# Splitting the first two MLP up products by token tile in a two-block transformer kernel

## The chip, the cores and the metric

The kernel runs on one core of one Trainium2 chip. The metric is the device time of one execution in microseconds (us), as the median of three runs. One further execution was recorded by the hardware profiler; durations and start times come from that execution, counted from the start of its span.

## The reference, cut to what matters

256 tokens of width 1024 in float32 go through two blocks. The first block has a windowed attention with a pooling mixer and a layer that gathers experts; the second has an attention and a recurrent branch, and an MLP. The change touches the seam between the second block's output projection and its MLP:

```python
h = h + rms_norm_2(merged @ w_out, attn_post_norm)
u = rms_norm_2(h, mlp_pre_norm)
m = jnp.square(jax.nn.relu(u @ w_mlp_up)) @ w_mlp_down     # 1024 -> 4096 -> 1024
h = h + rms_norm_2(m, mlp_post_norm)
```

## The kernel before, in words

**Numbers in two parts.** Nearly every product with a weight is a sum of three matmuls. A float32 value is kept as a rounded part and a rest, both of type fp32r, and `matmul3` (line 1639) adds high x high, high x low and low x high in PSUM. A weight tile of 128 x 1024 comes by DMA into `ring`, ScalarE (ACT) writes its high part (`split_hi`, line 541) and GpSimd (POOL) its low part (`split_lo`, line 437). The first two MLP weight tiles have homes of their own, `extra_hl` and `pq_hl`, so that they can be split ahead of time; the others use the four places of `w_hl`.

**Token tiles.** The 256 tokens are two tiles of 128, t = 0 and t = 1. `x` holds tokens in rows. `xT` holds the same transposed, features in rows and the 256 tokens in columns, in two parts.

**Output projection.** The sums of `w_out` stand in PSUM banks 4 and 5 (tile 0) and 6 and 7 (tile 1), one bank per half of 512 columns. For the last four weight tiles `row_products_by_tile` (line 1694) first does all products of tile 0 (24 matmuls of 512 columns), then the first half of tile 1 (12 matmuls), then its second half (12 matmuls), so that tile 0's norm can run beside tile 1's products.

**The seam.** For each tile ACT squares and sums the two halves (`first_sums`, `second_sums`, lines 958 and 962), VectorE (DVE) multiplies each half by the gain (`gained`, line 1575) and adds the scaled result to `x` (`new_x`, line 1584). Then TensorE transposes eight blocks of `x` (`transposes(3, t)`, line 1617). The MLP's norm isn't applied here: its scale goes through the MLP and is put right at the end. ACT copies each transposed block, multiplied by a gain column, into the high part of `xT` (`evac_xT`, line 554), and DVE computes the low part (`evac_xT`, line 1047). ACT and DVE take the 16 blocks in the order: blocks 0 to 3 of tile 0, 0 to 3 of tile 1, 4 to 7 of tile 0, 4 to 7 of tile 1.

**The first MLP products.** An up product is 24 matmuls (8 chunks of three), each with a 128 x 128 piece of the weight as the stationary operand and all 256 tokens as the moving one. The first two, m = 0 and 1, are interleaved in two halves of the chunks, as the order of `xT` allows: chunks 0 to 3 of m = 0, of m = 1, then chunks 4 to 7 of m = 0, of m = 1. A product with m = 2 or more waits until the result of m - 2 has gone through ACT (relu), DVE (square), ACT and DVE again (`hid_done`).

**What orders the work.** There is no scheduler; every engine's queue is the order of the code, and semaphores carry the dependences. An engine does nothing behind an instruction that waits. `keep_busy` (line 1861) issues matmuls whose result nobody reads, where TensorE would stand idle.

Of the kernel before, what the change touches and what calls it, by code (L numbers as in the profile page):

```python
# [31 lines left out]
P = 128  # L32
SEQ = 256
NT = SEQ // P
D = 1024
NC_ = D // P
# [40 lines left out]
W_BA, W_BL, W_OUT2, W_MLP, W_END = 90, 98, 106, 114, 178  # L77
# [3 lines left out]
F_BA, F_BL, F_UP = 82, 90, 98  # L81

C_N1, C_PS, C_AP, C_CW, C_CB, C_BA, C_BI, C_LAM, C_MP, C_QG, C_N2, C_END = 0, 8, 12, 20, 52, 60, 68, 76, 84, 92, 94, 102
# [49 lines left out]
def build(nc, A, out):  # L133
    ctx = ExitStack()
    with ctx:
# [8 lines left out]
        def banks(b, n=1):  # L144
            return ps[:, b:b + n, :].rearrange("p b n -> p (b n)")
# [7 lines left out]
        xT = sb("xT", [P, 2, NC_, SEQ], F32R)  # L153
# [126 lines left out]
        w_used, w_hi, w_lo, rgw_ld = map(sem, ("w_used", "w_hi", "w_lo", "rgw_ld"))  # L280
# [7 lines left out]
        xn_done, tr_done, xT_act, xT_dve = map(sem, ("xn_done", "tr_done", "xT_act", "xT_dve"))  # L288
# [4 lines left out]
        rg_done, proj_evac, gated_evac = map(sem, ("rg_done", "proj_evac", "gated_evac"))  # L293
# [207 lines left out]
        def _(act):  # L501
# [52 lines left out]
            def evac_xT(k, t, gain, chunks=range(NC_)):  # L554

                for c in chunks:
                    if c % 4 == 0:
                        act.wait_ge(tr_done, 4 * k + 2 * t + c // 4 + 1)
                    i = act.activation(xT[:, 0, c, t * P:(t + 1) * P],  # L559
                                       tr_banks(k, t)[:, c * P:(c + 1) * P], ACT.Identity,  # L560
                                       scale=1.0 if gain is None else cols[:, gain + c:gain + c + 1])
                    if c % 4 == 3:
                        i.then_inc(xT_act, 1)
# [33 lines left out]
            for t in range(NT):  # L597
                act.wait_ge(inv_done, norm_at(0, t) + 1)
                for half in range(2):
                    i = act.activation(v1[:, t, :, half, :], banks(6 + t)[:, P:2 * P].rearrange("p (k d) -> p k d", d=HD),  # L600
                                       ACT.Identity, scale=rinv[:, t:t + 1])
# [356 lines left out]
            def first_sums(n, t):  # L958
                act.wait_ge(sums_done, 3 + 3 * n + 2 * t + 1)
                first_half_square(3 + n, t, banks(4 + 2 * t))  # L960

            def second_sums(n, t, last):
                if t == 0:
                    act.wait_ge(sums_done, 3 + 3 * n + 2)
                else:
                    act.wait_ge(w_used, last)
                second_half_square(t, banks(5 + 2 * t))
                square_root(3 + n, t)
# [13 lines left out]
            first_sums(0, 0)  # L982
            second_sums(0, 0, W_OUT2 + 8)
            first_sums(0, 1)
            second_sums(0, 1, W_OUT2 + 8)
            for chunks in (range(4), range(4, 8)):
                for t in range(NT):
                    evac_xT(3, t, C_MP, chunks)
            split_hi(W_MLP + 2)
            act.dma_start(row_gain[:], A["mlp_post"].broadcast_to([P, D])).then_inc(row_ld, 16)  # L990
            def mlp_turn(i):
# [30 lines left out]
        def _(dve):  # L1022
# [24 lines left out]
            def evac_xT(k, t, gain, chunks=range(NC_)):  # L1047

                for c in chunks:
                    if c % 4 == 0:  # L1050
                        dve.wait_ge(xT_act, 4 * k + (2 * t + c // 4 if k < 3 else 2 * (c // 4) + t) + 1)
                    src = tr_banks(k, t)[:, c * P:(c + 1) * P]
                    i = dve.scalar_tensor_tensor(out=xT[:, 1, c, t * P:(t + 1) * P], in0=src,  # L1053
                                                 scalar=1.0 if gain is None else cols[:, gain + c:gain + c + 1],
                                                 in1=xT[:, 0, c, t * P:(t + 1) * P].bitcast(F32),
                                                 op0=ALU.mult, op1=ALU.subtract)
                    if c % 4 == 3:
                        i.then_inc(xT_dve, 1)
# [516 lines left out]
            def gained(r, n, t, half):  # L1575

                if half == 0:
                    dve.wait_ge(part_sq, part_at(r, t) + 1)
                else:
                    dve.wait_ge(sq_done, norm_at(r, t) + 1)  # L1580
                sums = banks(4 + 2 * t + half)
                dve.tensor_tensor(sums, sums, row_gain[:, HALVES[half]], ALU.mult).then_inc(gained_done, 1)
# [9 lines left out]
            for half in range(2):  # L1592
                gained(3, 0, 0, half)
            new_x(3, 0, 0)
            for half in range(2):
                gained(3, 0, 1, half)
            new_x(3, 0, 1)
            for chunks in (range(4), range(4, 8)):
                for t in range(NT):
                    evac_xT(3, t, C_MP, chunks)  # L1600
            with dve.Fori(0, 4) as i:
                for m in range(8):
                    up = banks((F_UP + m) % 2)[:, 0:SEQ]
# [12 lines left out]
        def _(pe):  # L1616
            def transposes(k, t):

                for c in range(NC_):
                    if c % 4 == 0 and k == 1:  # L1620
                        pe.wait_ge(mix_added, 2 * t + c // 4 + 1)
                    elif c % 4 == 0 and k == 3:
                        pe.wait_ge(post_step, 2 * t + c // 4 + 1)
                    elif c % 4 == 0 and k == 0:
                        pe.wait_ge(x_half if t == 0 and c == 0 else x_ld[t], 16)
                    elif c % 4 == 0:
                        pe.wait_ge(xn_done, xn_at(k, t, c // 4))
                    src = xn if k == 2 else x
                    i = pe.transpose(tr_banks(k, t)[:, c * P:(c + 1) * P],
                                     src[:, t, c * P:(c + 1) * P], ident[:])  # L1630
                    if c % 4 == 3:
                        i.then_inc(tr_done, 1)

            def weight(n, turn=None):

                pe.wait_ge(w_lo, n + 1 if turn is None else turn * 8 + (n + 1))
                return split_pair(n)

            def matmul3(dst, lhs, rhs, start, stop):


                pe.matmul(dst, lhs[0], rhs[0], start=start, stop=False)  # L1642
                pe.matmul(dst, lhs[0], rhs[1], start=False, stop=False)  # L1643
                return pe.matmul(dst, lhs[1], rhs[0], start=False, stop=stop)  # L1644

            def parts(pair, *where):
                return [pair[(slice(None), k) + where] for k in range(2)]

            def product(f, n, rhs, wait, turn=None, chunks=range(NC_)):

                w = weight(n, turn)
                wait()
                for c in chunks:
                    i = matmul3(banks(f % 2)[:, 0:SEQ], parts(w, c), rhs(c),
                                c == 0, c == NC_ - 1)

                if c == NC_ - 1:
                    i.then_inc(w_used, 1)
# [3 lines left out]
            def fresh_xTc(k):  # L1662

                def chunk(c):
                    if c % 2 == 0:
                        pe.wait_ge(xT_dve, 4 * k + (2 + c // 4 + 1 if k == 2 else 2 * (c // 4) + 2))
                    return xTc(c)
                return chunk

# [21 lines left out]
                    i = row_half(w, lhs, t, half, first, last)  # L1691
                return i

            def row_products_by_tile(weights, lhs, ready):

                for n, (w_at, chunk) in enumerate(weights):
                    ready(chunk)
                    w = weight(w_at)
                    for half in range(2):
                        i = row_half(w, lhs(chunk, 0), 0, half, False, n == len(weights) - 1)  # L1700
                        if n == len(weights) - 1:
                            i.then_inc(sums_done, 1)
                for half in range(2):
                    for n, (w_at, chunk) in enumerate(weights):
                        i = row_half(weight(w_at), lhs(chunk, 1), 1, half, False, n == len(weights) - 1)
                        if half == 1:
                            i.then_inc(w_used, 1)
                    if half == 0:
                        i.then_inc(sums_done, 1)

# [150 lines left out]
            def keep_busy(count, bank):  # L1861
                for _ in range(count):
                    pe.matmul(banks(bank)[:, 0:SEQ], ident[:], causal[:], start=True, stop=True)
# [203 lines left out]
            def merged(c):  # L2067
                pe.wait_ge(merged_done, 3 * c + 3)

            row_products_by_tile([(W_OUT2 + c, c) for c in range(4, 8)], rows_of_yT, merged)  # L2070
            transposes(3, 0)
            keep_busy(1, 0)
            transposes(3, 1)
            keep_busy(2, 0)
            for chunks in (range(0, 4), range(4, NC_)):
                for m in range(2):
                    product(F_UP + m, W_MLP + m, fresh_xTc(3),
                            lambda: pe.wait_ge(proj_evac, F_UP + m - 17), chunks=chunks)
            for i in range(4):
                turn = W_MLP + 16 * i  # L2080
                for m in range(0 if i else 2, 8):
# [108 lines left out]
```

## Time and profile before

| | |
|---|---|
| median of 3 runs | 1190.92 us (1190.57 to 1191.09) |
| profiled execution, its own time | 1191.53 us |
| its span | 1189.6 us |
| TensorE (PE) busy | 1055.7 us, 89% of the span |
| ScalarE (ACT) busy | 534.8 us, 45% |
| VectorE (DVE) busy | 649.4 us, 55% |
| GpSimd (POOL) busy | 687.8 us, 58% |
| chain that ended last | PE 54%, DMA 30%, DVE 7%, ACT 5% |

The profiled execution took 0.61 us longer than the median. PE is TensorE's matmul stream and PEld its weight loads, which overlap it. Consecutive matmuls overlap too: a row's duration is the latency of one, and what a matmul costs in a stream is the distance from its start to the next one's. In a timeline row, `ps<-xT,extra_hl` names the result first, then the moving operand, then the stationary one. A float32 matmul shows as two matmuls in the trace (two passes); one in fp32r and a transpose show as one.

### The profile page before, as it was taken

The numbers are of one execution on the slowest core, as the hardware profiler recorded it, in microseconds if no ns is written. First come the engines' busy times: TensorE is split into PE (matmuls) and PEld (weight loads), VectorE is DVE, ScalarE is ACT, GpSimd is POOL, SyncE is SP. The second block draws the span as 40 slices with busy tenths as digits, with TensorE's granted clock in tenths as the row PEclk, the third lists the DMA queues.
The fourth block names the chain that finished last, engine by engine and source line by source line (L and its number), as shares of the span: only waits on it lengthen the run. The fifth ranks groups of instructions, "written<-read, shape, count | busy, mean of one in ns | idle before, by whom it ended". The sixth has DMA issues, their size and how long they took to land.

```text
span 1189.6 us, 15224 instructions
## 1 busy us (share of the span) xinstructions
PE 1055.7 (89%) x5038; PEld 727.4 (61%) x5038; DVE 649.4 (55%) x1435; ACT 534.8 (45%) x1305; POOL 687.8 (58%) x431
## 2 busy tenths in 40 slices
PE   8997988889898877877777778999999999999998
PEld 7874544445454322322222224999999997998996
DVE  2577788877586575784765447323455543110212
ACT  6866434433422323323223235546666436554554
POOL 5834454344445433444344333985797886988885
PEclk9999999999999999899999999999999999999999
DMA  8779999999999999999999997763445554656553
GB/s 272 266 274 423 405 421 420 421 422 420 422 420 420 422 421 420 385 422 422 421 422 421 418 421 291 244 226 115 150 160 167 180 179 158 196 179 202 184 179 105
DMA packets 66532, 372.29 MB, mean 313 GB/s; under 512 B 7672, under 2 KB 8800, under 8 KB 33632
## 3 DMA queue, kind: packets, MB, share of 16 engines
q0 software_dynamic: 37152, 268.45, 54.5%
q1 hardware_dynamic: 26800, 97.02, 24.4%
q10 hardware_dynamic: 2512, 5.94, 1.5%
q8 instruction: 40, 0.66, 0.2%
q14 instruction: 28, 0.23, 0.1%
HBM read 369.80 MB, written 1.06 MB: 312 GB/s over the span
## 4 chain that ended last, share of the span: by engine, by line
PE 54%; DMA 30%; DVE 7%; ACT 5%; issue 3%; POOL 1%; ACTq 0%; DVEq 0%; POOLq 0%
DMA arena<-in_peer_uv,idx_all 30%; PE ps L1642 13%; PE ps L1946 12%; PE ps L1643 12%; PE ps L1644 12%; DVE arena L1415 3%; DVE arena L1546 1%; PE ps L2007 1%; ACT prob L774 1%; ACT wts L768 1%; ACT gel L761 1%; ACT xT L559 1%; POOL arena L461 0%; PE ps L1767 0%; PE ps L2022 0%
## 5 line engine op out<-in xcount | busy, mean ns | idle before, releaser
L1946 PE MATMUL ps<-arena,prob 128*128 128x512 f32 x1024 | 476.1, 611 | 118.5 <-ACT prob L774 118.5
L461 POOL DMA_INDIRECT arena<-in_peer_uv,idx_all x254 | 277.8, 1094 | 375.1 <-PE ps L1946 337.1
L1946 PEld LDWEIGHTS ps<-arena,prob 128*128 128x128 f32 x1024 | 188.7, 193 | 390.2 <-ACT prob L774 198.7
L445 POOL TENSOR_TENSOR w_hl<-ring,w_hl 128x1024 fp32r<-128x1024 f32 x146 | 365.9, 2518 | 105.4 <-ACT w_hl L552 104.7
L1415 DVE CUSTOM_DVE_ANT_0 arena<-arena,xn 128x1024 f32<-128x1024 f32 x256 | 312.0, 1224 | 191.4 <-DMA arena<-in_peer_uv,idx_all 189.0
L1642 PE MATMUL ps<-xT,w_hl 128*128 128x256 f32 x760 | 218.0, 287 | 1.7 <-DVE xT L1053 0.6
L1644 PE MATMUL ps<-xT,w_hl 128*128 128x256 f32 x760 | 215.2, 283 | 0.0
L1643 PE MATMUL ps<-xT,w_hl 128*128 128x256 f32 x760 | 215.2, 283 | 0.0
L761 ACT ACTIVATE gel<-acts 128x2 f32<-128x2 f32 (+1 forms) x130 | 26.5, 204 | 401.8 <-DVE acts L1415 401.3
L552 ACT ACTIVATE w_hl<-ring 128x1024 fp32r<-128x1024 f32 x157 | 165.4, 1058 | 84.7 <-PE ps L1644 80.1
L1642 PEld LDWEIGHTS ps<-xT,w_hl 128*128 128x128 f32 x760 | 145.9, 192 | 3.6 <-issue 2.0
L1643 PEld LDWEIGHTS ps<-xT,w_hl 128*128 128x128 f32 x760 | 145.9, 192 | 0.5 <-issue 0.5
L1644 PEld LDWEIGHTS ps<-xT,w_hl 128*128 128x128 f32 x760 | 145.9, 192 | 0.0
L774 ACT ACTIVATE prob<-ident,wts 128x128 f32<-128x128 f32 x252 | 85.5, 386 | 0.0
L1605 DVE TENSOR_TENSOR ps<-ps,arena 128x256 f32<-128x256 f32 x32 | 13.8, 432 | 116.4 <-ACT arena L999 116.4
L1642 PE MATMUL ps<-w_hl,yT 128*128 128x512 f32 x176 | 68.7, 390 | 0.0
L1643 PE MATMUL ps<-w_hl,yT 128*128 128x512 f32 x176 | 68.6, 390 | 0.0
L1644 PE MATMUL ps<-w_hl,yT 128*128 128x512 f32 x176 | 68.5, 389 | 0.0
L768 ACT ACTIVATE wts<-gel,gates 128x1 f32<-128x1 f32 x252 | 60.4, 286 | 11.7
L1642 PEld LDWEIGHTS ps<-w_hl,yT 128*128 128x128 f32 x176 | 33.1, 188 | 7.1 <-issue 0.4
L1644 PEld LDWEIGHTS ps<-w_hl,yT 128*128 128x128 f32 x176 | 33.0, 188 | 6.9
L1643 PEld LDWEIGHTS ps<-w_hl,yT 128*128 128x128 f32 x176 | 33.1, 188 | 6.5
(311 smaller groups left out, 1183.5 us busy)
## 6 DMA issues: line engine op xcount, KB each, us to landing
ring<-in_weights SPq DMA_DIRECT2D x174, 512.0 KB, 3.5
arena<-in_peer_uv,idx_all POOLq DMA_INDIRECT x254, 12.5
held<-in_weights SPq DMA_DIRECT2D x4, 512.0 KB, 6.7
arena<-in_rg_weights ACTq DMA_DIRECT2D x1, 2048.0 KB, 9.4
bias<-rel_scratch ACTq DMA_DIRECT2D x1, 1024.0 KB, 9.9
arena<-in_subkeys SPq DMA_DIRECT2D x1, 1024.0 KB, 6.7
out_x<-x ACTq DMA_DIRECT2D x4, 256.0 KB, 2.1
arena<-in_band SPq DMA_DIRECT2D x1, 768.0 KB, 6.9
```

What stands on the lines that cost most here:

```text
L445: pool.tensor_tensor(pair[:, 1], raw(n), pair[:, 0].bitcast(F32), ALU.subtract).then_inc(w_lo, 1)
L461: pool.indirect_dma_start(uv_slot(n), None, A["peer_uv"], bass.IndirectOffsetOnAxis(idx_all[:, h, c:c + 1], 0))\
L552: act.activation(split_pair(n)[:, 0], raw(n), ACT.Identity).then_inc(w_hi, 1)
L761: act.activation(gel[:, turn_cols(n, count)], acts[:, turn_cols(n, count)], ACT.Gelu).then_inc(gel_done, 1)
L768: act.activation(wts[:, turn_cols(m, 1)], gel[:, turn_cols(m, 1)], ACT.Identity, scale=gates[:, h % 2, m % SLOTS:m % SLOTS + 1]).then_inc( ...
L774: act.activation(diag[:, m % GRING, :], ident[:], ACT.Identity, scale=wts[:, turn_cols(m, 1)]).then_inc(diag_made, 1)
L1415: dve.tensor_tensor_reduce(u, u, xn[:, c // TOPK, :], 1.0, 0.0, ALU.mult, ALU.add, acts[:, turn_cols(n, 1)]).then_inc(dots_done, 1)
L1605: dve.tensor_tensor(up, up, hid[:, m, :], ALU.mult).then_inc(hid_sq, 1)
L1642: pe.matmul(dst, lhs[0], rhs[0], start=start, stop=False)
L1643: pe.matmul(dst, lhs[0], rhs[1], start=False, stop=False)
L1644: return pe.matmul(dst, lhs[1], rhs[0], start=False, stop=stop)
L1946: j = pe.matmul(banks(2 + 2 * t + half), diag[:, n % GRING, :], uv_slot(n)[:, D + half * 512:D + (half + 1) * 512], start=(h == 0 and c % ...
```

## The change

Tile 0's transposes move from behind the output projection into it: they now stand in the middle of tile 1's second half, after six of its 12 matmuls. ACT's and DVE's work on tile 0's eight blocks moves ahead of the second half of tile 1's norm. The first two up products are no longer done for all 256 tokens: all of tile 0 first (both m, all chunks, 128 columns each), then the transposes of tile 1, then all of tile 1. The weights and the arithmetic are the same.

```diff
             first_sums(0, 1)
+            evac_xT(3, 0, C_MP)
             second_sums(0, 1, W_OUT2 + 8)
-            for chunks in (range(4), range(4, 8)):
-                for t in range(NT):
-                    evac_xT(3, t, C_MP, chunks)
+            evac_xT(3, 1, C_MP)
             split_hi(W_MLP + 2)
...
             new_x(3, 0, 0)
-            for half in range(2):
-                gained(3, 0, 1, half)
+            gained(3, 0, 1, 0)
+            evac_xT(3, 0, C_MP)
+            gained(3, 0, 1, 1)
             new_x(3, 0, 1)
-            for chunks in (range(4), range(4, 8)):
-                for t in range(NT):
-                    evac_xT(3, t, C_MP, chunks)
+            evac_xT(3, 1, C_MP)
...
-            def row_products_by_tile(weights, lhs, ready):
+            def row_products_by_tile(weights, lhs, ready, late=lambda: None):
...
                             i.then_inc(w_used, 1)
+                        if half == 1 and n == len(weights) // 2 - 1:
+                            late()
...
-            row_products_by_tile([(W_OUT2 + c, c) for c in range(4, 8)], rows_of_yT, merged)
-            transposes(3, 0)
+            row_products_by_tile([(W_OUT2 + c, c) for c in range(4, 8)], rows_of_yT, merged,
+                                 lambda: transposes(3, 0))
+
+            def first_up(m, t, chunks):
+
+                w = weight(W_MLP + m)
+                at = slice(t * P, (t + 1) * P)
+                pe.wait_ge(proj_evac, F_UP + m - 17)
+                for c in chunks:
+                    if c % 4 == 0:
+                        pe.wait_ge(xT_dve, 4 * 3 + 2 * t + c // 4 + 1)
+                    i = matmul3(banks(m)[:, at], parts(w, c), parts(xT, c, at), c == 0, c == NC_ - 1)
+                if t == NT - 1 and c == NC_ - 1:
+                    i.then_inc(w_used, 1)
+
             keep_busy(1, 0)
-            transposes(3, 1)
-            keep_busy(2, 0)
-            for chunks in (range(0, 4), range(4, NC_)):
-                for m in range(2):
-                    product(F_UP + m, W_MLP + m, fresh_xTc(3),
-                            lambda: pe.wait_ge(proj_evac, F_UP + m - 17), chunks=chunks)
+            for t in range(NT):
+                if t == 1:
+                    transposes(3, 1)
+                    keep_busy(2, 2)
+                for chunks in (range(0, 4), range(4, NC_)):
+                    for m in range(2):
+                        first_up(m, t, chunks)
```

TensorE at the seam before: the output projection's last matmuls (moving `w_hl`, stationary `yT`), both tiles' transposes (`ident,x`), the matmuls that nobody reads (`causal,ident`), and the first up product (`xT,extra_hl`).

```order
L1642 MATMUL ps<-w_hl,yT 128x512
L1643 MATMUL ps<-w_hl,yT 128x512
L1644 MATMUL ps<-w_hl,yT 128x512
L1629 MATMUL ps<-ident,x 128x128 x8
L1863 MATMUL ps<-causal,ident 128x256
L1629 MATMUL ps<-ident,x 128x128 x8
L1863 MATMUL ps<-causal,ident 128x256 x2
L1642 MATMUL ps<-xT,extra_hl 128x256
```

The same place in the changed kernel, whose lines stand two lower in this part of the code:

```order
L1642 MATMUL ps<-w_hl,yT 128x512
L1627 MATMUL ps<-ident,x 128x128 x8
L1640 MATMUL ps<-w_hl,yT 128x512
L1641 MATMUL ps<-w_hl,yT 128x512
L1642 MATMUL ps<-w_hl,yT 128x512
L1640 MATMUL ps<-w_hl,yT 128x512
L1641 MATMUL ps<-w_hl,yT 128x512
L1642 MATMUL ps<-w_hl,yT 128x512
L1863 MATMUL ps<-causal,ident 128x256
L1640 MATMUL ps<-xT,extra_hl 128x128
```

and, 48 matmuls further on, where tile 0's part of the two products ends (`pq_hl` is the weight of m = 1):

```order
L1642 MATMUL ps<-xT,pq_hl 128x128
L1627 MATMUL ps<-ident,x 128x128 x8
L1863 MATMUL ps<-causal,ident 128x256 x2
L1640 MATMUL ps<-xT,extra_hl 128x128
L1641 MATMUL ps<-xT,extra_hl 128x128
```

Tile 0's eight transposes now have six matmuls of the output projection behind them, and tile 1's have the 48 matmuls of tile 0's products ahead of them. Instead of 48 matmuls of 256 columns there are 96 of 128.

VectorE at the seam before, where `ps<-ps,row_gain` is `gained`, `x<-ps,rinv,x` is `new_x` and `xT<-ps,cols,xT` the low part of `xT`:

```order
L1582 TENSOR_TENSOR ps<-ps,row_gain 128x512 x2
L1026 RECIPROCAL rinv<-root 128x1
L1588 SCALAR_TENSOR_TENSOR x<-ps,rinv,x 128x512 x2
L1582 TENSOR_TENSOR ps<-ps,row_gain 128x512 x2
L1026 RECIPROCAL rinv<-root 128x1
L1588 SCALAR_TENSOR_TENSOR x<-ps,rinv,x 128x512 x2
L1053 SCALAR_TENSOR_TENSOR xT<-ps,cols,xT 128x128 x16
```

and in the changed kernel:

```order
L1581 TENSOR_TENSOR ps<-ps,row_gain 128x512 x2
L1025 RECIPROCAL rinv<-root 128x1
L1587 SCALAR_TENSOR_TENSOR x<-ps,rinv,x 128x512 x2
L1581 TENSOR_TENSOR ps<-ps,row_gain 128x512
L1052 SCALAR_TENSOR_TENSOR xT<-ps,cols,xT 128x128 x8
L1581 TENSOR_TENSOR ps<-ps,row_gain 128x512
L1025 RECIPROCAL rinv<-root 128x1
L1587 SCALAR_TENSOR_TENSOR x<-ps,rinv,x 128x512 x2
L1052 SCALAR_TENSOR_TENSOR xT<-ps,cols,xT 128x128 x8
```

Eight of the 16 blocks moved ahead of `gained` for tile 1's second half. ACT's queue moved in the same way: eight of its copies now stand ahead of the square of that half.

## Rows read from the trace of the kernel before

**Rows 1.** Busy time by stretch; columns PE, PEld, DVE, ACT, POOL, clock, DMA, GB/s.

```profile
998.20:1003.90 5.70, 3.68 (x24) 2.62 (x22) 4.52 (x14) 4.50 (x17) 0.00 (x0) 1.00 0.20 68
1010.30:1180.00 169.70, 169.69 (x1087) 155.25 (x1088) 27.54 (x64) 88.31 (x137) 143.69 (x61) 1.00 0.55 179
```

**Rows 2.** Chain that ended last, at the seam; start, duration, engine and line.

```profile
999.11 0.70 DVE ps L1582
...
1000.72 0.67 PE ps L1629 x4
1001.41 0.69 ACT xT L559 x3
...
1002.59 1.14 DVE xT L1053 x4
...
1003.86 0.36 PE ps L1642
```

**Rows 3.** Timeline of PE across the seam; start, duration, line, operands, idle before.

```profile
995.47 0.39 PE L1642 MATMUL ps<-w_hl,yT 128*128 128x512 f32 x1
...
996.83 0.39 PE L1642 MATMUL ps<-w_hl,yT 128*128 128x512 f32 x1
...
998.19 1.03 PE L1629 MATMUL ps<-ident,x 128*128 128x128 f32 x8
999.06 0.60 PE L1863 MATMUL ps<-causal,ident 128*128 128x256 f32 x2
...
1001.87 1.03 PE L1863 MATMUL ps<-causal,ident 128*128 128x256 f32 x4
...
1006.80 0.28 PE L1642 MATMUL ps<-xT,extra_hl 128*128 128x256 f32 x1
...
1008.12 0.28 PE L1644 MATMUL ps<-xT,extra_hl 128*128 128x256 f32 x1
...
1010.32 0.36 PE L1642 MATMUL ps<-xT,w_hl 128*128 128x256 f32 x1 [0.47 <-DVE yT L1045]
```

**Rows 4.** Timeline of ACT at the seam.

```profile
996.38 0.29 ACT L534 ACTIVATE part_eps<-part_ssq,eps_col 128x1 f32<-128x1 f32 x1
998.39 0.60 ACT L539 ACTIVATE xn<-ps 128x512 f32<-128x512 f32 x1 [1.71 <-PE ps L1644]
...
1002.17 2.44 ACT L559 ACTIVATE xT<-ps,cols 128x128 fp32r<-128x128 f32 x9
1004.42 2.09 ACT L552 ACTIVATE w_hl<-ring 128x1024 fp32r<-128x1024 f32 x2
```

**Rows 5.** Timeline of DVE at the seam.

```profile
994.68 1.41 DVE L1588 SCALAR_TENSOR_TENSOR x<-ps,rinv,x 128x512 f32<-128x512 f32 x2
996.38 0.70 DVE L1582 TENSOR_TENSOR ps<-ps,row_gain 128x512 f32<-128x512 f32 x1 [0.30 <-ACT xn L532]
...
1002.59 3.19 DVE L1053 SCALAR_TENSOR_TENSOR xT<-ps,cols,xT 128x128 fp32r<-128x128 f32 x12 [0.23 <-ACT xT L559]
```

**Rows 6.** Timeline of PE in the attention, matmuls of 128 columns.

```profile
900.68 0.61 PE L2046 MATMUL ps<-arena,xn 128*128 128x128 f32 x4
901.12 0.39 PE L2046 MATMUL ps<-bias,xn 128*128 128x128 f32 x2
901.35 0.61 PE L2046 MATMUL ps<-arena,xn 128*128 128x128 f32 x4
```

**Rows 7.** Weight loads: min/median/max by line; groups by line and form.

```profile
L1721 PEld LDWEIGHTS ps<-arena,rel_sb x2: 82/84/85, 7.0 to 7.0; 32*8 32x8 f32 x2
...
L1642 PEld LDWEIGHTS ps<-xT,extra_hl 128*128 128x128 f32 x40 | 7.7, 191 | 1.7 <-issue 1.3 <-DVE w_hl L1073 0.2
```

**Rows 8.** Timeline of POOL behind the seam.

```profile
1005.74 4.76 POOL L445 TENSOR_TENSOR w_hl<-ring,w_hl 128x1024 fp32r<-128x1024 f32 x2 [9.88 <-ACT w_hl L552]
```

More of the change, by code:

```diff
@@ L1050, in evac_xT @@
                     if c % 4 == 0:
-                        dve.wait_ge(xT_act, 4 * k + (2 * t + c // 4 if k < 3 else 2 * (c // 4) + t) + 1)
+                        dve.wait_ge(xT_act, 4 * k + 2 * t + c // 4 + 1)
                     src = tr_banks(k, t)[:, c * P:(c + 1) * P]
@@ L1665, in chunk @@
                     if c % 2 == 0:
-                        pe.wait_ge(xT_dve, 4 * k + (2 + c // 4 + 1 if k == 2 else 2 * (c // 4) + 2))
+                        pe.wait_ge(xT_dve, 4 * k + 2 + c // 4 + 1)
                     return xTc(c)
```

## The prediction

> **What bounds the kernel now.** I read the busy time by stretch first [rows 1]. Behind 1010.3 us TensorE is busy for 169.69 of 169.70 us, so whatever moves the start of the up product m = 2 moves the end by as much. Ahead of it, between 998.2 and 1003.9 us, TensorE is busy for 3.68 of 5.70 us. This seam is the only place that the change touches, and the question is when m = 2 starts; before, at 1010.32 us [rows 3].
>
> The chain of waits tells what the seam waits for [rows 2]: DVE's `gained` for tile 1's second half (999.11), tile 1's transposes (1000.72), ACT's copies (1001.41), DVE's low parts (1002.59), the first up product (1003.86). From the first transpose of tile 1 to the first up matmul this is 3.14 us. Then 36 matmuls of the two up products decide: 24 of chunks 0 to 3, and 12 of chunks 4 to 7 of m = 0. The timeline of TensorE shows 11 steps of 0.120 us from 1006.80 to 1008.12 [rows 3], so 36 x 0.120 = 4.32 us, up to 1008.18. The rest, 2.14 us to 1010.32, is the way of m = 0 through ACT, DVE, ACT and DVE, which m = 2 waits for. The change leaves the 3.14 and the 2.14 us as they are, so the new start is T + 3.14 + 36p + 2.14, where T is the start of tile 1's transposes and p the step of a matmul of 128 columns.
>
> **When tile 1's transposes can start: the way through x.** Tile 0's transposes now come after six of the 12 matmuls of tile 1's second half, at 996.83 [rows 3]. Both halves of tile 0's x are there: `new_x` ran from 994.68 for 1.41 us [rows 5]. ACT has finished the small step behind the first half's square by 996.67 [rows 4]. Its first copy follows a first transpose by 0.69 us [rows 2], at 997.52, and its eight copies at 0.27 us each (9 in 2.44 us, [rows 4]) last until 999.68; the square of the second half stands behind them and starts about 1.2 us later than the 998.39 of before. That also covers the 0.87 us by which the eight transposes delay the end of the sums (998.19 to 999.06, [rows 3]). DVE's first low part follows ACT's first copy by 1.18 us [rows 2], at 998.70; `gained` of the first half is done by then (996.38 + 0.70, [rows 5]). Eight low parts at 0.266 us (12 in 3.19 us, [rows 5]) last until 1000.83, and `gained` of the second half, which stands behind them, starts there and not at 999.11 [rows 2]: 1.72 us later. Tile 1's x is late by as much, and T is 1002.44 at the earliest instead of 1000.72.
>
> **The way through TensorE.** Before tile 1's transposes TensorE now has to do tile 0's 48 matmuls. They start 1.27 us after DVE's first low part [rows 2], at 999.97; TensorE is free by then (six matmuls of 0.227 us, three steps of which are 0.68, and the 0.87 us of transposes bring the projection's end to 999.06, two passes of `keep_busy` at some 0.22 us to 999.5; [rows 3]). Chunks 4 to 7 are ready at 1000.83, before TensorE gets to them at the p that I take. So T is the later of 1002.44 and 999.97 + 48p. Where the second one decides, the difference to before is (999.97 + 48p - 1000.72) + 36p - 4.32 = 84p - 5.07 us.
>
> **What p is.** No fp32r matmul of 128 columns stands in the trace, so this cost is bounded from rows. From below: a 512-column step is 0.227 us (995.47 to 996.83 in six, [rows 3]), a 256-column one 0.120; on that straight line 128 columns cost 0.067 us. From above: a float32 product of 128 columns takes two passes of 0.112 us each (six passes from 900.68 to 901.35, [rows 6]), so 0.223 us, if a short fp32r matmul should fall back to that. Between them lies the row that is nearest in shape: one float32 pass over 128 columns with a stationary operand of its own, 0.112 us [rows 6]. The transposes, of the same shape, step at 0.109 us (0.87 us for eight, [rows 3]). I see no 128 x 128 load followed by a matmul that is much faster. The weight loads say why: a load with 8 columns takes 84 ns, one with 128 columns 191 ns [rows 7], so 120 columns more cost 107 ns. At 256 columns this hides behind the matmul; at 128 columns a matmul streams for less time than the next load needs. I take p = 0.112, an estimate from these rows: halving the columns gives almost nothing back per matmul, while their number doubles.
>
> The page "TensorE: Matmul & The Clock Gate" of the Trainium skill states this in its section on LDWEIGHTS: a load takes its number of columns divided by 1.2 GHz, so 106.7 ns for 128, and its section on the weight path's modes leaves float32 out of the fast load. The trace agrees, with 107 ns for 120 columns. By its figure p = 0.107 and the sum would be +3.9 us.
>
> **The sum.** 48 x 0.112 = 5.38 us puts T at 1005.35: tile 1's x will have been ready for some 2.9 us, but its transposes stand in the queue behind tile 0's products. T is 4.63 us later than before; 36 steps of 0.112 instead of 0.120 give 0.29 us back. That is +4.34 us. What else moves is hidden. Tile 1's eight copies end 2.85 us after T (0.69 + 2.16), at 1008.2, and the splitting of the next weight follows them as it did at 1004.42 [rows 4]; POOL's low part for m = 2, about 2.4 us [rows 8], ends 1.3 + 2.4 us after that, at 1011.9, with m = 2 starting at 1014.7. If that cover were gone, each us would count in full. ACT's load of the MLP's gain row, which moves behind tile 1's copies, is wanted only at the end, some 170 us later. The two matmuls of `keep_busy` (1.03 us at 1001.87, [rows 3]) again fill time in which TensorE would wait for `xT`. Both stretches run at the granted clock of 1.00 [rows 1], the 2.4 GHz level, and the new idle time (about 0.5 us ahead of tile 0's products, 1.4 us ahead of tile 1's) isn't more than the 2.0 us that TensorE idles there now.
>
> Against its own time, 1191.53 us, the profiled execution would become 1195.9; the median of the runs is 0.61 us below it, so I predict 1195.3.
>
> **The rivals.**
> - The short matmul streams at its own rate and the load doesn't bound it, so the change isn't slower. Speaking for it: from 512 to 256 columns the step fell by nearly half [rows 3], and loads do overlap matmuls. Against it: every 128-column matmul with a load of its own steps at 0.109 or more [rows 3, 6]. At 0.067: T = 1003.19, +0.6 us, a median of 1191.5. The difference passes 2.4 us at p = 0.089; below this it is within what can be told, and it is zero at p = 0.060. It can't get far below zero: at 0.053, all fixed cost gone, T is 1002.53 and the sum -0.6 us.
> - Beside this rival stands the same page's section on the back-to-back gap: about 81 ns for sustained pairs of load and matmul with 128 columns. By that figure the sum would be +1.7 us, a median of 1192.7; no row here steps that fast.
> - Short fp32r matmuls fall to the float32 rate of 0.223 us. For it: all fp32r matmuls of the kernel before have 256 or 512 moving columns, so the trace can't exclude it. Against it: at 256 columns fp32r shows no sign of two passes. T = 1010.7, +13.7 us, 1204.6.
> - The change gains as the idle time suggests: TensorE idles for 2.0 us between 998.2 and 1003.9 [rows 1], and if tile 0's products filled it without delaying tile 1, about 2 us would go, 1189. Against it: the products can't begin before 999.97, and DVE alone delays tile 1's x by 1.72 us. It would take copies and low parts that begin well ahead of the times worked out above.
>
> **How the numbers follow.** Forecast 0.62, at p from 0.105 to 0.122, so 1194.7 to 1196.1; not slower by p below 0.09, 0.16; float32 rate, 0.18; a real gain, 0.04. A difference of 0.2%, 2.4 us, is about what a measurement of this kernel can tell from none. Faster 0.04; within, 0.16; slower 0.62 + 0.18 = 0.80. The range takes in both bounds of the unknown p, 1191.4 to 1204.8; the likeliest case's own range is 1194 to 1197.
>
> **What would show it.** In the profile of the changed kernel: the matmuls `xT,extra_hl` of 128 columns step at 0.11 us (near 0.07 or 0.22 one of the rivals is right); tile 1's transposes begin right behind tile 0's last product, without idle time ahead of them, and `new_x` of tile 1 ended some 2 us earlier; `gained` of tile 1's second half starts about 1.7 us later; m = 2 starts near 1014.7. If instead the transposes wait for x, or m = 2 waits for POOL, the steps above are wrong.

## The result, and the profile after

| | before | changed | ratio, 95% interval |
|---|---|---|---|
| median | 1190.82 us (4 runs) | 1198.98 us (4 runs, 1194.58 to 1200.67) | 1.0058 [1.0046, 1.0069] |
| profiled execution, own time | 1191.53 us | 1194.58 us | |
| PE busy | 1055.7 us | 1061.0 us | |
| same kernel, a second time | 1191.21 us (21 runs) | 1195.87 us (5 runs, 1194.74 to 1199.66) | 1.0039 [1.0026, 1.0053] |
| a third time | 1190.72 us (12 runs) | 1198.32 us (6 runs, 1194.96 to 1201.51) | 1.0055 [1.0037, 1.0073] |

Slower, and not by one amount: some executions lie 3.5 to 4.7 us above the median of before beside them, others 6.7 to 10.8. The first amount is the forecast one; the second needs the experiments. (The ratio in the last column isn't that of the two medians.)

The timeline of TensorE in the changed kernel's first profile answers to [rows 3]; line numbers are two lower than before.

```profile
995.68 1.03 PE L1627 MATMUL ps<-ident,x 128*128 128x128 f32 x8
...
998.77 0.30 PE L1640 MATMUL ps<-xT,extra_hl 128*128 128x128 f32 x1 [0.24 <-DVE xT L1052]
998.90 0.27 PE L1641 MATMUL ps<-xT,extra_hl 128*128 128x128 f32 x1
...
1004.04 0.28 PE L1642 MATMUL ps<-xT,pq_hl 128*128 128x128 f32 x1
1004.15 1.06 PE L1627 MATMUL ps<-ident,x 128*128 128x128 f32 x8
...
1007.26 0.30 PE L1640 MATMUL ps<-xT,extra_hl 128*128 128x128 f32 x1 [1.18 <-DVE xT L1052]
...
1013.37 0.35 PE L1640 MATMUL ps<-xT,w_hl 128*128 128x256 f32 x1 [0.57 <-DVE yT L1044]
```

Everything ahead of the seam ran 1.15 us earlier in this execution (995.68 instead of 996.83 at the seventh matmul of the last half), so times are compared from that mark. From it to m = 2 before took 13.49 us, and now 17.69: 4.20 us more. The 46 steps from 998.90 to 1004.04 are 0.1117 us each; tile 1's transposes start right behind tile 0's last product, without idle time.

DVE's timeline answers to [rows 5]:

```profile
997.50 2.16 DVE L1052 SCALAR_TENSOR_TENSOR xT<-ps,cols,xT 128x128 fp32r<-128x128 f32 x8 [1.56 <-ACT xT L559]
999.57 0.69 DVE L1581 TENSOR_TENSOR ps<-ps,row_gain 128x512 f32<-128x512 f32 x1
1000.17 0.15 DVE L1025 RECIPROCAL rinv<-root 128x1 f32<-128x1 f32 x1
1000.36 1.41 DVE L1587 SCALAR_TENSOR_TENSOR x<-ps,rinv,x 128x512 f32<-128x512 f32 x2
1005.99 2.16 DVE L1052 SCALAR_TENSOR_TENSOR xT<-ps,cols,xT 128x128 fp32r<-128x128 f32 x8 [4.22 <-ACT xT L559]
```

`gained` of tile 1's second half starts at 999.57 behind tile 0's eight low parts; from the mark that is 1.61 us later than before. Tile 1's x is complete at 1001.77, and its transposes start 2.4 us later. The busy time by stretch, with the length of the stretch first and then the columns of [rows 1]:

```profile
998.77:1004.15 5.38, 5.38 (x49) 5.38 (x49) 2.96 (x8) 0.59 (x3) 0.00 (x0) 1.00 0.00 2
1004.15:1013.37 9.22, 7.48 (x62) 6.93 (x62) 3.02 (x10) 5.43 (x13) 4.72 (x2) 1.00 0.33 108
```

In the first stretch TensorE is busy throughout, but so is its weight load (second busy number): 5.38 of 5.38 us. The clock is 1.00 in both, and the profiled execution is 3.05 us longer than before's: 4.20 in the seam, less the 1.15 us by which it came there earlier.

### The profile page after: what moved, and what is told of

Same layout as the page of the kernel before. It is cut to its first block, busy times and chain, and to the rows that moved or that the text cites. A ratio compares the mean times of both kernels' runs of the same rounds, so it can differ in the third digit from the quotient of the medians.

```text
span 1192.7 us, 15324 instructions
## 1 busy us (share of the span) xinstructions
PE 1061.0 (89%) x5086; PEld 732.5 (61%) x5086; DVE 651.8 (55%) x1435; ACT 534.6 (45%) x1305; POOL 686.8 (58%) x431
## 4 chain that ended last, share of the span: by engine, by line
PE 55%; DMA 29%; DVE 7%; ACT 5%; issue 3%; POOL 1%; DVEq 0%; ACTq 0%; POOLq 0%
DMA arena<-in_peer_uv,idx_all 29%; PE ps L1946 13%; PE ps L1640 13%; PE ps L1641 12%; PE ps L1642 12%; DVE arena L1414 3%; DVE arena L1545 1%; PE ps L2007 1%; ACT prob L774 1%; POOL arena L461 1%; ACT xT L559 1%; ACT wts L768 1%; ACT gel L761 1%; PE ps L1767 0%; PE ps L2022 0%
```

## The experiments

In all profiles "seam" is the time from the seventh matmul of the last output half to the first matmul of the MLP's down product (`w_hl,yT`): 30.83 us before, 35.03 in the changed kernel. Where that mark is no row of its own, it is the first transpose less 1.36 us (six matmuls).

| kernel | seam against before | timed against before, median | interval of the ratio |
|---|---|---|---|
| changed, second time | +8.17 us | +4.7 us | 1.0026 to 1.0053 |
| changed, third time | +8.2 us | +7.6 us | 1.0037 to 1.0073 |
| split_only | +3.83 us | +5.0 us | 1.0022 to 1.0050 |
| move_only | +1.53 us | +1.7 us | 1.0005 to 1.0023 |
| early_turn | +1.92 us | +2.5 us | 1.0011 to 1.0029 |
| half_load | -0.13 us | +0.1 us | 0.9995 to 1.0015 |
| narrow_run | +14.85 us | +15.8 us | 1.0110 to 1.0147 |
| filled | +4.2 us | +4.7 us | 1.0027 to 1.0054 |
| filled2 | +4.2 us | +4.4 us | 1.0024 to 1.0048 |
| emptied | +8.2 us | +9.4 us | 1.0063 to 1.0089 |
| pairs | -1.03 us | -0.8 us | 0.9984 to 1.0002 |
| pairs2 | -1.03 us | -0.5 us | 0.9986 to 1.0005 |

**again: the changed kernel a second time** (no edit).

> The changed kernel once more, unchanged. Its profiled execution was 3.05 us longer than that of before, but its three timed runs 7.7 to 9.5 us, at a mean granted clock of 0.985 to 0.989 instead of 0.991. Theory A (the seam costs a fixed 4.2 us by order and step; what is beyond comes from TensorE's clock in some stretch): the seam from the seventh last output matmul to m = 2 takes 17.7 us again, runs spread between 1194 and 1201 us, and longer runs have lower mean clocks. Theory B (the seam itself varies, a wait that is at times longer): the seam takes up to 22 us where the run is long, at the same clock.

Its profile fell on a long execution, 1199.66 us. Busy time by stretch, the clock in the third column from the end:

```profile
1004.00:1010.70 6.70, 5.52 (x46) 5.09 (x46) 2.16 (x8) 4.07 (x10) 1.49 (x1) 1.00 0.19 78
1010.70:1021.00 10.30, 10.30 (x51) 10.30 (x51) 1.72 (x4) 3.43 (x6) 7.55 (x4) 0.50 0.40 130
1021.00:1040.00 19.00, 19.00 (x143) 18.28 (x143) 5.14 (x12) 11.37 (x19) 14.05 (x7) 1.00 0.49 164
```

For 10.3 us the granted clock is 0.50, the 1.2 GHz level. The timeline shows where:

```profile
1008.36 0.30 PE L1640 MATMUL ps<-xT,extra_hl 128*128 128x128 f32 x1 [1.18 <-DVE xT L1052]
...
1010.62 0.28 PE L1642 MATMUL ps<-xT,pq_hl 128*128 128x128 f32 x1
...
1011.08 0.41 PE L1642 MATMUL ps<-xT,pq_hl 128*128 128x128 f32 x1
...
1016.20 0.41 PE L1642 MATMUL ps<-xT,pq_hl 128*128 128x128 f32 x1
1016.41 0.52 PE L1640 MATMUL ps<-xT,w_hl 128*128 128x256 f32 x1
```

The fall comes inside tile 1's narrow matmuls; the 24 steps from 1011.08 to 1016.20 take 0.213 us each. Up to 1010.62 the seam is the same as in the first profile, so theory B falls: no wait got longer. At the down product the seam is +8.17 us, of which the fall is 8.17 - 4.20 = 4.0 us (about half of it ahead of m = 2, which comes 19.63 us behind the mark, not 17.7). That is the second amount. Theory A's other sign, that longer runs have a lower mean clock, came out only in part: the run of 1197.88 us has 0.992, that of 1195.87 us 0.989. So not every long run need be one with a fall here.

**split_only.** Before, with the products split and nothing moved:

```diff
-            for chunks in (range(0, 4), range(4, NC_)):
-                for m in range(2):
-                    product(F_UP + m, W_MLP + m, fresh_xTc(3), ...
+            for t in range(NT):
+                for chunks in (range(0, 4), range(4, NC_)):
+                    for m in range(2):
+                        ...
+                        pe.wait_ge(xT_dve, 4 * 3 + 2 * (chunks[0] // 4) + t + 1)
+                        for c in chunks:
+                            i = matmul3(banks(m)[:, at], parts(w, c), parts(xT, c, at), ...
```

> Before, with only the first two products split: all of tile 0 (48 matmuls of 128 columns), then all of tile 1, behind both tiles' transposes; copies and low parts in before's order. Theory A: products can start about 1.1 us earlier than before (tile 0's chunks 0 to 3 are ready first), then 84 steps of 0.1115 us where 36 of 0.120 were: 9.37 - 4.32 - 1.11 = +3.9 us in the seam. If the narrow matmuls are also what lowers the clock, the timed runs are +8 us; if the moved transposes and copies are, they are +4 us. Rival (short matmuls are cheap, the loss came from tile 1's late transposes): +0 to +1 us.

+3.83 us in the seam, against +3.9 expected. The first narrow matmul starts 4.36 us behind the start of tile 0's transposes, from where it took 5.67 us before ([rows 2, 3]); the steps cost more than this gives back:

```profile
1000.20 1.03 PE L1629 MATMUL ps<-ident,x 128*128 128x128 f32 x8
...
1004.56 0.41 PE L1642 MATMUL ps<-xT,extra_hl 128*128 128x128 f32 x1
...
1016.15 0.36 PE L1642 MATMUL ps<-xT,w_hl 128*128 128x256 f32 x1 [0.57 <-DVE yT L1045]
```

The split alone is most of the loss, and the late transposes aren't needed for it. Its runs spread from 1193.99 to 1197.42 us, with a median nearer to the +4 us of no fall than to +8. The profile is that of the longest, and has a clock of 1.00 at the seam: of the 5.9 us by which it is longer than before's, 3.83 lie in the seam and 2.0 ahead of it. These come at the start of the span, where six matmul passes that take 1.56 us in before's profile

```profile
7.77 1.56 PE L1715 MATMUL ps<-causal,ident 128*128 128x256 f32 x6
```

take 2.93 here:

```profile
8.27 2.93 PE L1715 MATMUL ps<-causal,ident 128*128 128x256 f32 x6
```

**move_only.** The changed kernel with the products whole again:

```diff
-            for t in range(NT):
-                if t == 1: ...
-                for chunks in (range(0, 4), range(4, NC_)):
-                    for m in range(2):
-                        first_up(m, t, chunks)
+            transposes(3, 1)
+            keep_busy(2, 0)
+            for chunks in (range(0, 4), range(4, NC_)):
+                for m in range(2):
+                    pe.wait_ge(xT_dve, 4 * 3 + 2 + chunks[0] // 4 + 1)
+                    product(F_UP + m, W_MLP + m, xTc, ...
```

> The changed kernel with tile 0's transposes, copies and low parts moved as there, but the first two products for all 256 tokens at once, behind both tiles' transposes. Theory A: only the way through x is left, tile 1's second-half gain waits for eight low parts: +1.6 us, as in the changed kernel's trace, where that half's gain started 1.6 us later. If the move is what lowers the clock, the timed runs are some 4 us above that; if the narrow matmuls are, they are not. Rival (the move costs nothing, as ACT and DVE idle there): 0 us or below.

```profile
996.56 1.03 PE L1627 MATMUL ps<-ident,x 128*128 128x128 f32 x8
...
1002.05 1.31 PE L1627 MATMUL ps<-ident,x 128*128 128x128 f32 x8 [2.65 <-DVE x L1587]
...
1005.10 0.39 PE L1640 MATMUL ps<-xT,extra_hl 128*128 128x256 f32 x1 [0.87 <-DVE xT L1052]
...
1011.57 0.36 PE L1640 MATMUL ps<-xT,w_hl 128*128 128x256 f32 x1 [0.47 <-DVE yT L1044]
```

Tile 1's transposes start 5.49 us behind the mark; before it was 3.89. The way through x alone costs 1.53 us. TensorE idles 2.65 us here ahead of tile 1's transposes and 0.87 us ahead of the whole products, and the 11 runs lie within 1 us (1192.55 to 1193.49): nothing like a clock fall. The two parts make 3.83 + 1.53 = 5.4 us, the change 4.2: there the delay of x is hidden behind tile 0's products. The 0.4 us that remain beyond split_only's 3.83 weren't taken apart.

**early_turn.** Tile 1's transposes between tile 0's two halves:

```diff
             for t in range(NT):
-                if t == 1:
-                    transposes(3, 1)
-                    keep_busy(2, 2)
                 for chunks in (range(0, 4), range(4, NC_)):
+                    if t == 0 and chunks[0] == 4:
+                        transposes(3, 1)
```

> The changed kernel with tile 1's transposes between tile 0's chunks 0 to 3 and 4 to 7, and the two matmuls that nobody reads left out. Theory A (tile 1's x was ready 2.6 us before its transposes could start, because 48 narrow matmuls stood ahead): with 24 ahead the transposes start at about 24 x 0.1115 = 2.7 us behind tile 0's first matmul, tile 1's products start when tile 0's end, the seam is +2.1 us against before, 2.1 us better than the changed kernel. Rival (the queue position doesn't matter, ACT and DVE decide): as the changed kernel, +4.2 us.

```profile
1002.95 1.06 PE L1627 MATMUL ps<-ident,x 128*128 128x128 f32 x8
1003.77 0.30 PE L1640 MATMUL ps<-xT,extra_hl 128*128 128x128 f32 x1
...
1012.57 0.36 PE L1640 MATMUL ps<-xT,w_hl 128*128 128x256 f32 x1 [0.57 <-DVE yT L1044]
```

No idle time is left ahead of tile 1's products, and the seam is +1.92 us (expected +2.1): the place in the queue was worth 2.3 us. It is still slower than before; the 96 narrow steps remain.

**half_load.** The stationary operand of the narrow matmuls cut to 64 columns, which leaves out half of the features of those two products:

```diff
-                    i = matmul3(banks(m)[:, at], parts(w, c), parts(xT, c, at), ...
+                    i = matmul3(banks(m)[0:64, at], [v[:, 0:64] for v in parts(w, c)], parts(xT, c, at), ...
```

> The changed kernel, but the first two products' narrow matmuls take only 64 of the 128 weight columns as their stationary operand, so half of those two products' features are left out. The matmuls still stream 128 columns each. Theory A (a step of 0.1115 us is the time of one 128-column load, the stream itself is shorter): with half the load the step falls to about 0.067 us (the line through 0.227 at 512 and 0.120 at 256 columns), tile 1's transposes start 2.1 us earlier, and the seam is +0.6 us against before instead of +4.2. Rival (a short fp32r matmul streams at half rate, whatever its load): the step stays at 0.11 us and the seam at +4.2 us.

```profile
1000.17 0.22 PE L1640 MATMUL ps<-xT,pq_hl 128*64 128x128 f32 x1
...
1000.89 0.22 PE L1640 MATMUL ps<-xT,extra_hl 128*64 128x128 f32 x1
```

Twelve steps in 0.72 us: 0.060 each, with the same 128 moving columns as the 0.1117 before. So 128 moving columns need no more than 0.060 us to stream, the load sets the step of a narrow matmul, and the rival (half rate for short fp32r matmuls) falls. The edit halves the rows of the result too, but these can't be what sets the step: a matmul of 256 columns writes twice as much as a narrow one in 0.120 us. The step was expected at 0.067 us and the seam at +0.6; the seam is -0.13 us, at the step for which the prediction's formula gave zero.

**narrow_run.** Before, with the products m = 2 to 7 split by tile in the same way, far from the seam (each product first for tile 0, then for tile 1; the code is like that of split_only).

> Before, with the up products m = 2 to 7 of the first MLP turn done tile by tile in matmuls of 128 columns, where TensorE has no idle time between them; the seam is as before. By steps alone: six products of 48 x 0.1115 = 5.35 us instead of 2.88, +14.8 us. Theory N (the clock fell in a run of the changed kernel because narrow matmuls run for long): the granted clock falls to 0.50 in this stretch of 32 us, the step becomes 0.214 us, as at 1011 us in that run, and the loss is 25 us or more. Rival G (it fell because of the idle 1.2 us ahead of tile 1's products): the clock stays at 1.00 and the loss is +14.8 us.

```profile
1011.88:1044.00 32.12, 32.12 (x288) 32.12 (x288) 5.15 (x12) 10.52 (x19) 16.71 (x8) 1.00 0.36 125
```

288 steps in 32.1 us are 0.1115 us each, and +14.85 us in the seam up to the down product (+14.8 expected). The clock stays at 1.00: narrow matmuls without idle time don't bring it down in this profile. There are two runs of this kernel and one profile.

**filled and filled2.** The idle time ahead of tile 1's products filled:

```diff
-                    keep_busy(2, 2)
+                    keep_busy(5, 2)
```

> The changed kernel with six more passes of matmuls that nobody reads behind tile 1's transposes, 1.3 us, so that TensorE isn't idle ahead of tile 1's products (1.18 us idle before). The seam stays at +4.2 us. Rival G (idle time brings the clock down): no run loses it, all runs lie within 1 us of +4.2 us. Theory N (the narrow matmuls do): runs still spread by up to 5 us, as with the changed kernel (1194.7 to 1199.7).

> The changed kernel with TensorE kept busy up to tile 1's products, a second time: +4.2 to +4.7 us in all runs. Theory G: no run at +8 us; theory N: as many of them as the changed kernel has.

```profile
1005.80 2.32 PE L1863 MATMUL ps<-causal,ident 128*128 128x256 f32 x10
1008.02 0.30 PE L1640 MATMUL ps<-xT,extra_hl 128*128 128x128 f32 x1
```

This is the second one's timeline: no idle time ahead of tile 1's products, where 0.24 us remain ahead of tile 0's. Both profiles have the clock at 1.00 behind the seam. The 11 runs of the two go from 1194.51 to 1197.44 us, where the changed kernel beside the second went to 1201.51.

**emptied and again2.** The seam without any matmuls that nobody reads, and the changed kernel beside it:

```diff
-            keep_busy(1, 0)
...
-                    keep_busy(2, 2)
```

> The changed kernel without the matmuls that nobody reads at the seam, so that TensorE idles 0.6 to 0.7 us ahead of tile 0's products and about 2 us ahead of tile 1's. At full clock nothing moves: +4.2 us in the seam, about +4.7 us timed. Theory G (idle time around the narrow matmuls brings the clock down): the granted clock falls behind the seam more often than with the changed kernel, in most runs, each then 4 us longer or more, so a median of +8 us. Theory N (a chance event that has nothing to do with the idle time): as the changed kernel beside it.

> The changed kernel a third time, beside the two others of this call: +4.7 us in most runs; in some, 4 us more, with a granted clock of 0.50 for some 10 us behind the seam where the profile catches one.

```profile
1007.33 0.30 PE L1640 MATMUL ps<-xT,extra_hl 128*128 128x128 f32 x1 [2.05 <-DVE xT L1052]
```

The busy time by stretch of the same execution:

```profile
1009.00:1010.00 1.00, 1.00 (x10) 1.00 (x9) 0.00 (x0) 0.00 (x0) 1.00 (x1) 0.86 0.00 0
1010.00:1019.00 9.00, 9.00 (x44) 9.00 (x44) 1.71 (x4) 3.42 (x6) 6.17 (x4) 0.50 0.38 118
```

That is emptied: TensorE idles 2.05 us ahead of tile 1's products, then a clock of 0.50 for about 10 us. All five runs are long, 1198.63 to 1201.26, and the seam is +8.2 us. The changed kernel beside it has both kinds of run (1194.96 and 1195.37; 1198.20 to 1201.51), and its profile shows a fall too:

```profile
1008.90:1019.00 10.10, 10.10 (x49) 10.10 (x49) 1.71 (x4) 3.42 (x6) 6.77 (x4) 0.50 0.33 105
```

Theory G holds in this form: more idle time at this seam, more long runs; with it filled, none seen. That the fall is chance and has nothing to do with the idle time falls: 5 of 5 runs of emptied lie above 1198 us, 4 of 6 of the changed kernel beside it (8 of 15 in all), and 0 of 11 of the two filled ones. The mean granted clock of each run points the same way: 0.984 to 0.987 in emptied's five, 0.985 to 0.989 in seven of those eight runs of the changed kernel, 0.988 to 0.994 in the eleven. It is a hint and no count: the eighth run (1198.20 us) has 0.993, and the clock falls elsewhere too, in before's profile to a mean of 0.83 from 180 to 190 us.

**pairs and pairs2.** Before with whole products, tile 1's first blocks handed over in pairs, and one of the two matmuls behind its transposes that nobody reads left out:

```diff
-            for chunks in (range(4), range(4, 8)):
-                for t in range(NT):
-                    evac_xT(3, t, C_MP, chunks)
+            for t, first, last in ((0, 0, 2), (1, 0, 2), (0, 2, 4), (1, 2, 4), (0, 4, 8), (1, 4, 8)):
+                evac_xT(3, t, C_MP, range(first, last))
...
-            for chunks in (range(0, 4), range(4, NC_)):
+            for chunks in (range(0, 2), range(2, 4), range(4, NC_)):
```

> Before, with the products left at 256 columns and tile 0's transposes left in place, but a finer hand-over at the seam: tile 1's first four blocks go through ACT and DVE as two pairs in PSUM banks of their own (4 and 5, the other four in 6), DVE takes pairs of tile 0 and 1 in turn, and the products begin with chunks 0 and 1. Theory A (the way of tile 1's blocks through ACT and DVE is what TensorE waits for; the number and the width of the matmuls must stay): the first product starts when two blocks are through instead of four, 1.1 to 1.4 us earlier, and the whole time falls by as much, to about 1189.9 where before has 1191.2. Rival (TensorE then waits for the next pair and gives it back): 0 us.

> The finer hand-over once more, unchanged, since its first 11 runs (0.07% below before, interval 0.9984 to 1.0002) could not tell it from before. Theory A (its seam was 1.03 us shorter in the profile, and nothing gives that back): again 0.7 to 1.0 us below before. Rival (chance): at or above before.

```profile
1001.43 1.31 PE L1639 MATMUL ps<-ident,x 128*128 128x128 f32 x8 [1.06 <-DVE x L1599]
...
1003.32 0.36 PE L1652 MATMUL ps<-xT,extra_hl 128*128 128x256 f32 x1
...
1010.00 0.36 PE L1652 MATMUL ps<-xT,w_hl 128*128 128x256 f32 x1 [0.47 <-DVE yT L1054]
```

The first product follows tile 1's first transpose after 1.89 us instead of 3.14, and the seam is 1.03 us shorter. The same in the second profile. The times are below before twice, by 0.07% and 0.05%, but both intervals hold 1: it can't be told from before by its time.

## Why the prediction was right, and where not

- **The formula of the seam** (84p - 5.07 us): right. It gave +4.34, the profile +4.20; at the half load's p it gave zero, the profile -0.13.
- **p = 0.112**, the largest unknown: right, 0.1117. The nearest row in shape decided it. That the load is the reason, then an inference from load durations, is shown by half_load. The Trainium skill's page "TensorE: Matmul & The Clock Gate", section on LDWEIGHTS, gives a load its columns divided by 1.2, in ns, which is 106.7 ns for 128. At a granted clock of 1.00 the step measured is 5 ns above that; at 0.50 it was 0.213 us, so there the figure doesn't hold. The same page of the Trainium skill, section on the back-to-back gap, has about 81 ns for sustained pairs of load and matmul at 128 columns. No run shows it: the steps are 60 ns with 64 stationary columns and 112 ns with 128.
- **The way through x**, +1.72 us: 1.61 in the changed kernel, 1.53 as a whole in move_only, and hidden behind tile 0's products as stated.
- **T by the way through TensorE**: 1005.35 predicted, 1004.15 + 1.15 = 1005.30 measured.
- **The cover** by POOL: right, m = 2 waited for DVE's `hid_done` chain, as before (`<-DVE yT` in its row).
- **The clock: the step that failed.** The prediction held the clock to be safe since the new idle time "isn't more than the 2.0 us that TensorE idles there now". The sum of the idle time isn't what counts. In the changed kernel's profile it is 0.24 + 1.18 us, less than before, and in both later profiles the clock falls to 0.50 for some 10 us, which costs 4.0 us. The prediction put this term at nothing. These 4.0 us are about what lies between the point, 1195.3, and the median, 1198.98, if the clock fell in the first set's three long runs too: they have no profile of their own, but mean clocks of 0.985 to 0.989. The six runs at 1194.6 to 1195.9 are where the forecast cost alone puts them.
- **The range.** That 1198.98 lies in 1191.4 to 1204.8 is luck. The range was so wide for the doubt about p, which the runs settled at the value taken; the clock wasn't what it allowed for, and the likeliest case's own range, 1194 to 1197, misses the median.
- **The rivals**: steps of 0.067 or 0.223 us and a gain from filled idle time are excluded by the timeline.

At this seam the clock falls, in the profiles kept, only where two things meet. Idle time with whole products doesn't bring it down (move_only), narrow matmuls without idle time don't (narrow_run, 32 us), the two together do (emptied in all five runs, by their times; the changed kernel in some). The changed kernel and the filled one differ only ahead of tile 1's products, so the fall needs the 1.18 us there; filled keeps the 0.24 us ahead of tile 0's. That the products must be narrow is argued across kernels: whole products with 2 us of idle time right ahead of them were not run. In half_load, with narrow matmuls, half the load and the same idle time, the profile has no fall either, and the eight runs have mean clocks of 0.989 to 0.993; why is open. Open is also why the changed kernel falls in one execution and not in the next.

The remaining spread of 2 to 3 us, which before's runs have too (1189.8 to 1193.7), lies ahead of the seam in the profiles: from the down product to the end every profile takes 161.9 to 162.0 us, but the mark stands between 995.53 and 998.83 us. The two latest marks, those of split_only and narrow_run, come from the first 13 us of the span, where the six passes shown under split_only take 2.93 us, against 1.56 in all other profiles. Why they do isn't shown. In which of the timed runs the clock fell at the seam isn't recorded; that rests on their times, their mean clocks and three profiles with a fall.

## What to carry to other kernels

Halving the moving columns of a matmul pays only while its stream is longer than the load of its stationary operand; here, with 128 x 128 loads in fp32r, that ends at about 256 columns (steps of 0.120 us at 256, 0.112 at 128), and splitting further doubles the count at nearly the same step. Before filling an idle stretch with work that was cut for it, look at what stands behind that work in the same in-order queue: here the transposes that the critical path waited for stood behind 48 matmuls. And where narrow matmuls meet idle time, look at the granted clock of several executions, since one profile can miss a fall that many runs have.

## What the runs showed of the hardware that was not expected

At a granted clock of 0.50 a matmul of 128 columns and one of 256 take the same step: 0.213 us from 1011.08 to 1016.20 for the first, and 0.213 us for the 19 steps of the second from 1016.73 on in the same execution. At 1.00 they are 0.112 and 0.120. So the load, which sets the narrow step, slows down with the clock. And a part of the cost of a change can be its effect on the clock behind it: 4.0 us of some 8 here, about half of it from m = 2 on, in matmuls that the change does not touch.
